# Expert weight reads with 8 KB contiguous per partition in a one-core hybrid attention and MoE block

**Trace summary.** One profiled execution on the slowest core, in us unless ns is written; L12 is line 12 of the kernel. 1 busy time (PEld: TensorE's weight loads), 2 busy tenths in 40 slices (PEclk: granted clock), 3 DMA queues, 4 the chain that ended last, 5 costly groups with the idle time before them and its releaser, 6 DMA issues.

```text
span 1038.0 us, 10965 instructions
## 1 busy us (share of the span) xinstructions
PE 852.6 (82%) x4307; PEld 431.3 (42%) x4307; DVE 291.9 (28%) x789; ACT 191.0 (18%) x485; POOL 72.5 (7%) x57
## 2 busy tenths in 40 slices
PE   3699999999999899998387888888676777777774
PEld 2354444444444344354343444444333333333432
DVE  1306999523234422233413111111011101110110
ACT  4205221334334520021110111110011101100110
POOL 1000000000000000000201111111011101110101
PEclk9999999999999999999598999999999999999998
DMA  9932000633502910695579999999999999999994
GB/s 329 375 139 81 1 0 1 243 128 116 163 0 62 382 43 1 226 405 177 194 253 387 390 387 387 387 387 388 388 383 388 388 376 385 386 380 385 381 387 141
DMA packets 110724, 269.82 MB, mean 260 GB/s; under 512 B 7624, under 2 KB 10720, under 8 KB 107616
## 3 DMA queue, kind: packets, MB, share of 16 engines
q1 hardware_dynamic: 100448, 255.50, 66.4%
q0 software_dynamic: 6912, 8.41, 3.5%
q10 hardware_dynamic: 3328, 5.43, 1.4%
HBM read 265.11 MB, written 12.58 MB: 268 GB/s over the span
## 4 chain that ended last, share of the span: by engine, by line
DMA 44%; PE 38%; DVE 11%; issue 2%; ACT 2%; SPq 1%; POOL 0%; POOLq 0%; ACTq 0%; DVEq 0%
DMA ring<-in_w_expert_gate 39%; PE bank L866 8%; PE bank L964 5%; PE bank L985 5%; PE bank L1061 3%; DMA ring<-in_w_ada 3%; PE bank L909 3%; DVE idx L1233 3%; PE bank L763 3%; DVE top L1232 3%; PE bank L933 2%; PE bank L843 2%; PE bank L1072 2%; PE bank L826 2%; PE bank L787 1%
## 5 line engine op out<-in xcount | busy, mean ns | idle before, releaser
L1061 PE MATMUL bank<-ring,scr 128*64 128x256 f32 x1376 | 160.3, 388 | 45.0 <-ACT scr L734 24.3
L1061 PEld LDWEIGHTS bank<-ring,scr 128*64 128x64 f32 x1376 | 98.6, 139 | 108.6 <-issue 20.9
L866 PE MATMUL bank<-hT,ring 128*128 128x512 f32 x192 | 88.5, 594 | 2.1 <-ACT ring L621 2.1
L1547 DVE TENSOR_TENSOR scr<-bank,scr 128x256 f32<-128x256 f32 x32 | 13.6, 425 | 253.5 <-PE bank L1061 253.5
L763 PE MATMUL bank<-con,scr 128*128 128x128 f32 x400 | 60.4, 284 | 29.6 <-DVE scr L1547 19.1
L843 PE MATMUL bank<-ring,hT 128*128 128x512 f32 x192 | 83.2, 593 | 0.7 <-ACT r L641 0.7
L497 POOL DMA_INDIRECT out_y<-scr,row_i x32 | 49.8, 1555 | 444.0 <-DVE scr L1551 296.9
L1551 DVE SCALAR_TENSOR_TENSOR scr<-bank,weights_out,bias_ada 128x512 f32<-128x512 f32 x32 | 24.0, 751 | 188.7 <-PE bank L1072 188.7
L763 PEld LDWEIGHTS bank<-con,scr 128*128 128x128 f32 x400 | 43.8, 142 | 73.9 <-issue 36.2
L1072 PE MATMUL bank<-ring,scr 128*64 128x512 f32 x176 | 47.0, 682 | 13.6 <-DMA ring<-in_w_expert_down 11.7
L964 PE MATMUL bank<-r,ring 128*128 128x512 f32 x128 | 56.2, 595 | 0.8 <-DVE r L1325 0.8
(11 more groups left out here) (205 smaller groups left out, 851.8 us busy)
## 6 DMA issues: line engine op xcount, KB each, us to landing
ring<-in_w_expert_gate SPq DMA_DIRECT2D x32, 2048.0 KB, 16.2
ring<-in_w_expert_up SPq DMA_DIRECT2D x11, 2048.0 KB, 10.8
ring<-in_w_expert_down SPq DMA_DIRECT2D x11, 2048.0 KB, 11.7
hT<-in_w_expert_up SPq DMA_DIRECT2D x11, 2048.0 KB, 10.8
qk<-in_w_expert_down SPq DMA_DIRECT2D x11, 2048.0 KB, 11.6
qk<-in_w_expert_up SPq DMA_DIRECT2D x10, 2048.0 KB, 10.8
r<-in_w_expert_down SPq DMA_DIRECT2D x10, 2048.0 KB, 11.0
ring<-in_w_ada SPq DMA_DIRECT2D x9, 2048.0 KB, 15.6
```

Of the source, the lines that this page charges most:

```text
L866: last = mm(GATE_BANKS[u][:, :], wide(cG[n, half])[:, k, P * d:P * (d + 1)], hT[:, k], start=k == 0, stop=k == KD - 1)
L1061: last = mm(bank[2 + n][64 * h:64 * (h + 1), 0:256], xT[:, k, SLOTS * s:SLOTS * (s + 1)], w[:, k, 256 * h:256 * (h + 1)], start=k == 0, st ...
```

**Starting point.**

| what | before |
|---|---|
| median of 3 runs (lowest to highest) | 1046.29 us (1044.91 to 1049.19) |
| profiled execution, span | 1038.0 us |
| TensorE matmul busy, whole span | 852.6 us (82%) |
| 600 to 1000 us: DMA share, rate | 1.04, 385 GB/s |
| 600 to 1000 us: TensorE matmul busy | 308.06 of 400 us |
| chain that ended last: DMA of the gate weights | 39% of the span |
| transpose matmul in the expert stage (L763) | 273 ns median, 182 recorded |
| packets, whole span | 110724; 10720 under 2 KB, 107616 under 8 KB |

**Task.**

```python
h2 = rms_norm(x, g_norm_ffn) * (1.0 + sc_f) + sh_f
# hierarchical_moe: top-1 of 4 groups, top-2 of its 8 experts, weights in combine
for grp in range(N_GROUPS):
    cw = jnp.where((g_sel == grp)[:, None], combine, 0.0)
    a = jnp.einsum('td,edf->tef', hf, w_gate[grp])      # w_gate, w_up: 8 x 1024 x 512
    u = jnp.einsum('td,edf->tef', hf, w_up[grp])
    hid = jax.nn.silu(a) * u * cw[..., None]
    y = y + jnp.einsum('tef,efd->td', hid, w_down[grp])  # w_down: 8 x 512 x 1024
x = x + gt_f * y_ffn
```

**Change tried.** The rows of a weight are dealt to the partitions in runs of neighbours. For gate and up, contraction index h*512 + 4*p + r lies on partition p, so that four rows of 2 KB are read as one run of 8 KB; for down it is h*256 + 2*p + c, two rows of 4 KB. Each partition still receives 16 KB of a piece. The transposes take every fourth (hidden: every second) column of their input, so that activations come out in the same order. The router weights, the gain and the modulation columns of this half follow. The rest of the mixer half is untouched.

```diff
-        eg_dram = A["w_expert_gate"][0].rearrange("g e (k p) n -> (g e) p k n", p=P)
-        ed_dram = A["w_expert_down"][0].rearrange("g e (k p) n -> (g e) p k n", p=P)
+        eg_dram = A["w_expert_gate"][0].rearrange("g e (h p r) n -> (g e) p h (r n)", h=2, r=4)
+        ed_dram = A["w_expert_down"][0].rearrange("g e (h p c) n -> (g e) p h (c n)", h=2, c=2)
+        def expert_halves(s):
+            return [slot(x).rearrange("p (h n) -> p h n", h=2) for x in eslots[s]]
...
-                    src = e_dram[n][bass.ds(e, 1)].rearrange("o p k n -> (o p) k n")
-                    sp.dma_start(expert_weights(s)[n], src).then_inc(piece_in[s][n], 16)
+                    src = e_dram[n][bass.ds(e, 1)].rearrange("o p h n -> (o p) h n")
+                    sp.dma_start(expert_halves(s)[n], src).then_inc(piece_in[s][n], 16)
...
+        xn2_by_four = xn2.rearrange("p u (g q r) -> p u g r q", g=2, r=4)
+        xg_by_four = [x.rearrange("p (g q r) -> p g r q", g=2, r=4) for x in xg]
+        hid_by_two = hid.rearrange("p (q c) -> p c q", c=2)
...
-                    last = transpose(bank[k // 4][:, P * (k % 4):P * (k % 4 + 1)], xg[u][:, P * k:P * (k + 1)])
+                    last = transpose(bank[k // 4][:, P * (k % 4):P * (k % 4 + 1)], xg_by_four[u][:, k // 4, k % 4])
...
-                        last = transpose(bank[4][:, P * c:P * (c + 1)], hid[:, P * c:P * (c + 1)])
+                        last = transpose(bank[4][:, P * c:P * (c + 1)], hid_by_two[:, c])
...
-            act.dma_start(wr[:, :, :], A["w_route"].rearrange("(k p) n -> p k n", p=P)).then_inc(router_in, 16)
+            for g in range(2):
+                act.dma_start(wr[:, 4 * g:4 * (g + 1), :].rearrange("p r n -> p (r n)"),
+                              A["w_route"].rearrange("(g p r) n -> g p (r n)", g=2, r=4)[g]).then_inc(router_in, 16)
```

More of the change, by code:

```diff
@@ L150, in build_block @@
         route_bias = sb("route_bias", [P, NROUTE])
-        rows24 = sb("rows24", [24, P])
+        rows16 = sb("rows16", [16, P])
         cols24 = sb("cols24", [P, 24])
@@ L182, in build_block @@
         ident, tri, ones = C("ident"), C("tri"), C("ones")
+        rows_ffn = idx[0:2, 0, :]
         win = C("win")
@@ L372, in expert_weights @@
                     d.rearrange("p (k n) -> p k n", k=4))
-        eg_dram = A["w_expert_gate"][0].rearrange("g e (k p) n -> (g e) p k n", p=P)
-        eu_dram = A["w_expert_up"][0].rearrange("g e (k p) n -> (g e) p k n", p=P)
-        ed_dram = A["w_expert_down"][0].rearrange("g e (k p) n -> (g e) p k n", p=P)
+        eg_dram = A["w_expert_gate"][0].rearrange("g e (h p r) n -> (g e) p h (r n)", h=2, r=4)
+        eu_dram = A["w_expert_up"][0].rearrange("g e (h p r) n -> (g e) p h (r n)", h=2, r=4)
+        ed_dram = A["w_expert_down"][0].rearrange("g e (h p c) n -> (g e) p h (c n)", h=2, c=2)
+        def expert_halves(s):
+            return [slot(x).rearrange("p (h n) -> p h n", h=2) for x in eslots[s]]
         GROUPS = [(n, b) for b in range(NB) for n in range(2)]
@@ L440, in _ @@
                         sp.wait_ge(*left[at])
-                    sp.dma_start(expert_weights(t)[n], e_dram[n][t]).then_inc(piece_in[t][n], 16)
+                    sp.dma_start(expert_halves(t)[n], e_dram[n][t]).then_inc(piece_in[t][n], 16)
             def load_tile(j, s, e):
@@ L530, in _ @@
         def _(act):
-            for k, name in enumerate(("g_norm_mix", "g_norm_ffn", "c")):
-                act.dma_start(rows24[8 * k:8 * k + 8, :], A[name][0].rearrange("(k p) -> k p", p=P)
+            for k, name in enumerate(("g_norm_mix", "c")):
+                act.dma_start(rows16[8 * k:8 * k + 8, :], A[name][0].rearrange("(k p) -> k p", p=P)
                               ).then_inc(rows_in, 16)
+            act.dma_start(rows_ffn, A["g_norm_ffn"][0].rearrange("(g n) -> g n", g=2)).then_inc(rows_in, 16)
             ba = A["b_ada"].rearrange("o (m g n) -> o g m n", m=3, g=4)
@@ L766, in _ @@
             pe.wait_ge(rows_in, 48)
-            nc.tensor.transpose(bank[1][:, 0:24], rows24[:, :], ident[0:24, 0:24]).then_inc(cols_pe, 1)
+            by_four = rows_ffn.rearrange("g (p r) -> g r p", r=4)
+            for r in range(4):
+                nc.tensor.transpose(bank[1][:, 16 + 2 * r:18 + 2 * r], by_four[:, r], ident[0:2, 0:2])
+            nc.tensor.transpose(bank[1][:, 0:16], rows16[:, :], ident[0:16, 0:16]).then_inc(cols_pe, 1)
             for n in range(2 * NB):
@@ L792, in modulation_columns @@
                 pe.wait_ge(ada_dve, m + 1)
+                if m == 0:
+                    tiles = mod[:, :].rearrange("p (j q) -> p j q", j=4)
+                else:
+                    tiles = mod[:, :].rearrange("p (q j) -> p j q", j=4)
                 for j in range(4):
-                    last = transpose(bk[:, P * j:P * (j + 1)], mod[:, P * j:P * (j + 1)])
+                    last = transpose(bk[:, P * j:P * (j + 1)], tiles[:, j])
                 last.then_inc(adaT_pe, 1)
@@ L994, in transpose_normed @@
                     for k in range(4):
-                        last = transpose(bank[4 + h][:, P * k:P * (k + 1)], xn2[:, b % 2, P * (4 * h + k):P * (4 * h + k + 1)])
+                        last = transpose(bank[4 + h][:, P * k:P * (k + 1)], xn2_by_four[:, b % 2, h, k])
                     last.then_inc(x2T_pe, 1)
@@ L1001, in route @@
                 if b == 0:
-                    pe.wait_ge(router_in, 32)
+                    pe.wait_ge(router_in, 48)
                 else:
@@ L1114, in _ @@
             dve.wait_ge(cols_pe, 1)
-            step(v.tensor_copy(cols24[:, :], bank[1][:, 0:24]))
+            mark(v.tensor_copy(cols24[:, 0:8], bank[1][:, 0:8]))
+            mark(v.tensor_copy(cols24[:, 8:16].rearrange("p (g r) -> p r g", r=4),
+                               bank[1][:, 16:24].rearrange("p (r g) -> p r g", r=4)))
+            step(v.tensor_copy(cols24[:, 16:24], bank[1][:, 8:16]))
             v.tensor_copy(cb[:, :, :], cols24[:, 16:24].unsqueeze(2).broadcast_to([P, KD, 32])).then_inc(cols_dve, 1)
@@ L1393, in router_logits @@
                 if b == 0:
-                    dve.wait_ge(router_in, 32)
+                    dve.wait_ge(router_in, 48)
                 v.tensor_tensor(logits[:, b], bank[6][:, 0:NROUTE], route_bias[:, :], ALU.add).then_inc(lg_dve, 1)
```

**Outcome.** The kernel now needs 2.6% less time.

| | before | after |
|---|---|---|
| median of 4 runs each, side by side | 1047.74 us (1044.91 to 1049.27) | 1018.05 us (1016.56 to 1021.51) |
| ratio, 95% interval | | 0.9735 (0.9707 to 0.9762) |
| profiled execution, span | 1038.0 us | 1014.6 us |
| 600 to 1000 us: rate, DMA share | 385 GB/s, 1.04 | 404 GB/s, 1.01 |
| packets, whole span | 110724 | 52617 |

The kernel is 2.65% faster, about 27.8 us by the ratio. The two profiled executions differ by 23.4 us.

The account below looks back on a forecast made before the run. The prediction took weight reads at full DMA engines to bound the kernel from 587 us on. Faster expert reads save 27 us, small start terms cancel: 1046.3 - 27 = 1019 us, 8 times in 10 between 1011 and 1029.

Parts of the forecast that it names:

- What bounds the stage: Expert stage from 587 us: successive gate reads set the end at 17.0 us per expert; TensorE would need 14.45 us.
- The rates: Weight reads: 422 GB/s in 8 KB runs, 386 in 2 KB runs; about 0.98 us saved per expert.
- The split: Per expert, gate and up go from 10.85 to 9.94 us, saving 0.91; down goes from 5.04 to 4.97 us.
- How many experts count: Twenty-nine experts read from 526 us on, all but the first few against full DMA engines: 26 to 28 us saved.
- The small loads at the start: Router weights at the start, in longer runs, give at most 1 us; a few more small instructions take about as much.
- The feared way out, slow transposes: Expert-stage transposes reading columns 16 bytes apart: 273 ns grown fourfold, TensorE 19.4 us per expert, end near 1120 us.

**Why the prediction was right.**

**Main cause.** The expert stage, the second half of the kernel, waits for its weight reads with the DMA engines full, and a read goes faster when the same bytes travel in fewer, longer pieces (a piece is contiguous both in memory and in the buffer). Gate and up went from 2 KB to 8 KB pieces and down from 4 KB to 8 KB. The stage's rate rose from 385 to 404 GB/s (600 to 1000 us), an expert took 16.05 instead of 17.00 us, and the kernel went from 1047.74 to 1018.05 us. Four packets of 2 KB took 4 x 86 = 344 ns by their median, one of 8 KB 309 ns. Shown by running it both ways, beside a kernel before that took 1043.38 us on that chip: with the same neighbouring rows read by the same partitions but written in separate 2 KB pieces, the kernel took 1039.0 us and the stage ran at 389 GB/s; with 8 KB pieces and the same number of reads it took 1020.11 us at 407 GB/s. With gate and up alone put back to far-apart 2 KB rows it took 1041.31 us, 0.3% under the kernel before. The changed kernel as it stands was not timed on that chip.

**What bounds the stage.** The forecast said that the end is set by a chain of gate reads from 587 us on, and that TensorE needs only 14.45 us per expert. That held: the chain that ended last still runs from gate read to gate read, from 588 us on. TensorE's own pace is now 29.2 / 2 = 14.6 us per expert (584.29 - 555.07 for a pair), 1.4 us under the 16.05 of the reads.

**The rates.** The forecast took 422 GB/s for 8 KB from the reads of the modulation weights and 386 for 2 KB from those of the output projection, and from these 0.98 us per expert. Measured: 0.955. This was the step that made the number right: the kernel before already held both piece lengths against full DMA engines. The stretches it was read from were short, and rates of 2 us swing: after the change the same unchanged modulation reads show 442 and then 406 GB/s in neighbouring stretches of 2 us. But over the 8 us from 342 to 350, in which nearly all packets are of 8 KB, the rate is 422 before and 417 after (407 to 410 in three of the other kernels that were run), so the price was roughly sound. The expert stage with 8 KB pieces stays below it, at 407 GB/s from 600 to 900 us. The Trainium skill's page "DMA: Bandwidth & Descriptors", section "Specifications", gives 512 B as the least transfer for line rate. By the runs here that is not the end of it: in this kernel 2 KB pieces went at 386 and 8 KB pieces at 422, and the measurement decides.

**The split.** Down was expected to bring 0.07 us of the 0.98 per expert, gate and up the rest. With the gate and up reads alone put back, 3 us of the gain stayed, 0.1 us per expert (with all smaller parts of the change in it); the interval of those runs is wide, 0.4 to 5.4 us.

**How many experts count.** The forecast had 26 to 28 us, from 27 to 29 experts. This count was the weak step. The profiled pair shows 25 intervals and 23.9 us; the savings of the four gate reads between 526 and 587 us did not show, since TensorE set the pace there. The timed pair shows 27.8 us, with an interval of 25 to 31; the 8 KB pieces with each gate and up piece issued as two reads, timed beside 18 runs of the kernel before, show 2.4%, or 25 us. So the count of experts was probably 2 to 4 too high, and that 1018.05 us fell so close to 1019 is in part luck. The profile of the kernel before is of a quick execution: its span of 1038.0 us stands for about 1040 us of device time (an estimate, since spans lie some 2.3 us under the times in the 18 runs), 5 us under the lowest of the four timed ones. Why those four were slower stays open.

**The small loads at the start.** At most 1 us was expected from the router weights and as much against it from new small instructions. The first gate matmul comes 0.5 us later than before (520.77 against 520.27): no net gain there, as forecast.

**The feared way out, slow transposes.** The forecast feared that transposes which read every fourth column would take four times as long and put the end near 1120 us; it counted 32 experts there, against 27 to 29 for the gain. They did become slower, but little, and not where it was priced: the transposing matmul went from 273 to 284 ns. The transposed tile is loaded as TensorE's weights, and it is this load that shows the stride. The weight loads of the transposes in the expert stage, before and after (count: shortest/median/longest ns, first and last start):

```profile
L763 PEld LDWEIGHTS bank<-con,scr x178: 137/140/144, 541.9 to 994.5; 128*128 128x128 f32 x178
```

```profile
L774 PEld LDWEIGHTS bank<-con,scr x182: 194/211/221, 542.7 to 998.7; 128*128 128x128 f32 x182
```

140 became 211 ns. Twelve of them in a pair are 0.85 us, but most of it hides under matmuls: a pair of experts took 29.22 instead of 28.89 us of TensorE's chain. Up to 587 us that chain sets the pace, and there it cost: the lag of 0.5 us at the first gate matmul is 1.2 us where the reads take over (584.29 against 583.07). From there on the reads are slower still, and none of it reaches the end.

**What to carry to other kernels.**

Where a stage waits for weights with the DMA engines full, count the pieces and not only the bytes: dealing neighbouring rows of the contraction index to one partition merges their reads, and costs a strided read in the transposes of the activations, here 0.33 us of TensorE's time per pair of experts. Look for another load of the same kernel with the longer piece, and take its rate in the trace as the price; then compare the new pace with that of the engine that comes next, here 16.05 us against 14.6. It is the piece on both sides that counts: neighbouring rows that were not also neighbours in the buffer gained 0.5% here (1039.0 against 1043.38 us), where merged ones gained 2.4% (1020.11 us).

**What the runs showed of the hardware.**

- The same bytes take longer in more packets. By the records of the weight reads a packet of 2 KB took 86 ns, of 4 KB 159, of 8 KB 309 (medians), the 2 KB one the same whether the rows were far apart or neighbours. From these an estimate of the fixed part is 9 to 13 ns for each packet (2 x 86 - 159 and 2 x 159 - 309). By the chains it comes out near that: per expert the change takes away 1792 packets, 112 for each of 16 engines, and 0.955 us, an estimate of 8.5 ns for each. From 2 to 4 KB in gate and up it is 0.63 us for 64 packets, 9.8 ns; from 4 to 8 KB 0.17 us for 32, 5.3 ns, on a difference close to the noise of one trace. The Trainium skill's page "DMA: Bandwidth & Descriptors", section "Why small descriptors are slow (HBM only)", names a fixed overhead of about 3 cycles per packet on the engine's inner bus. The runs agree that there is a fixed cost, and show it to matter still at 2 KB, where it is about a tenth of the time of a packet (2048 B at 386/16 GB/s are 85 ns). An estimate by that section's way of counting, 2048/32 + 3 = 67 cycles, makes it 4 to 5%; the measurement decides, and what makes up the rest is open.
- A read side that is contiguous over 8 KB gave no faster packets when the write side was not: the kernel with neighbouring rows in separate places made 102793 packets, as many as with far-apart rows (101769) apart from the doubled number of reads, and ran at 389 GB/s, against 407 with the rows joined.
- A 128x128 float32 weight load of TensorE that takes every fourth or second element of its source took 211 ns instead of 140 (in loads apart: 211 for every fourth, 206 for every second). The Trainium skill's page "SBUF — State Buffer", section "Door 1: The DMA port swizzle", says that SBUF is read in lines of 16 bytes and that a stride is free up to 4 float32 elements. Here strides of 4 and 2 elements were not free, none of the 182 loads being under 194 ns, and the measurement decides.
